# Eleven score batches in place of fourteen in the mixer of a two-layer trunk, with another order of masks, splits and drains

## The diff under test

Query tile 0 has only 128 keys, so its 4-head batches were 512 score columns wide. Now all eight heads of it form one batch of 1024 columns, as the 4-head batches of query tile 1 have; the batches go from fourteen to eleven. The value products of a batch group follow in four places of the loop in place of seven and one behind it, the two DSA sums go to separate columns, and the last batch is weighed inside the loop. In steps 0 and 2 the mask of batch k + 2 stands ahead of the weighing of batch k + 1. Unit 13 is split ahead of the loop, and in step 1 the split stands ahead of the mask. A round of the indexer's top-k moves forward. In the projections the two parts of a unit's split stand between the drains.

The diff, with unchanged lines and two small helpers (`slot_of` gives way to the table `SLOT`) left out:

```diff
@@ -83,21 +83,21 @@
...
-def _nsa(qt):
-    return [("sel", qt, 0), ("sel", qt, 1), ("win", qt, 0), ("win", qt, 1), ("cmp", qt, 0)]
-
-
-BATCHES = _nsa(0) + _nsa(1) + [("dsa", qt, g) for qt in range(2) for g in range(2)]
+BATCHES = [
+    ("sel", 0, 0), ("win", 0, 0), ("cmp", 0, 0),
+    ("sel", 1, 0), ("sel", 1, 1), ("win", 1, 0), ("win", 1, 1), ("cmp", 1, 0),
+    ("dsa", 0, 0), ("dsa", 1, 0), ("dsa", 1, 1)]
 NB = len(BATCHES)
...
-VALUE_GROUPS = [(0, 1), (2, 3), (4,), (5, 6), (7, 8), (9,), (10, 11), (12, 13)]
-VALUES_AT = {1: 0, 3: 1, 4: 2, 6: 3, 8: 4, 9: 5, 11: 6}
+VALUE_GROUPS = [(0,), (1,), (2,), (3, 4), (5, 6), (7,), (8,), (9, 10)]
+VALUES_AT = {2: (0, 1, 2), 4: (3,), 7: (4, 5), 10: (6, 7)}
 GROUP_END = {("nsa", 0): 3, ("nsa", 1): 6, ("dsa", 0): 7, ("dsa", 1): 8}
 NG = len(VALUE_GROUPS)
-SLOT_FREE = {5: 1, 7: 2, 10: 4, 12: 5}
+SLOT = {0: 0, 1: 1, 3: 2, 4: 3, 5: 0, 6: 1, 8: 2, 9: 0, 10: 1}
+SLOT_FREE = {5: 1, 6: 2, 8: 4, 9: 5}
 LEAD = 2
@@ -110,7 +110,8 @@
...
 def heads_of(b):
-    return 8 if BATCHES[b][0] == "cmp" else 4
+    kind, qt, _ = BATCHES[b]
+    return 4 if kind != "cmp" and qt else 8
@@ -377,7 +371,8 @@
...
-        strip_sums = TO[:, :, 0:P].rearrange("p a (k i) -> p a k i", k=4)
+        def strip_sums(col):
+            return TO[:, :, col : col + P].rearrange("p a (k i) -> p a k i", k=4)
@@ -788,7 +783,8 @@
...
                     act.wait_ge(values_done, l * NG + GROUP_END[branch, tok])
-                    act.activation(by_strips(dst, ks, tok), strip_sums, ACT.Copy).then_inc(t_hi_done, 1)
+                    col = P if (branch, tok) == ("dsa", 1) else 0
+                    act.activation(by_strips(dst, ks, tok), strip_sums(col), ACT.Copy).then_inc(t_hi_done, 1)
@@ -858,6 +854,7 @@
...
                     kcT[:, 0:N_CMP], turn_bank("cmpo")[:, 0:N_CMP], ACT.Copy, scale=0.5).then_inc(kc_done, 1)
+                split(l, at, 13)
                 exps(1)
@@ -869,7 +866,8 @@
...
                     c, tok = Z_CHUNKS + k // 2, k % 2
-                    split(l, at, 2 * c + 1 + tok)
+                    if k:
+                        split(l, at, 2 * c + 1 + tok)
                     drain_gate(c, tok)
@@ -877,15 +875,15 @@
...
                             )
-                    if k in (5, 10):
-                        split_o("nsa", k // 10, ychi, 0)
+                    if k in (3, 8):
+                        split_o("nsa", k // 8, ychi, 0)
                     if k + LEAD < NB:
...
                 split_o("dsa", 0, xhi, 4)
+                split_o("dsa", 1, xhi, 4)
                 split(l, at, 26)
                 split(l, at, 27)
-                split_o("dsa", 1, xhi, 4)
                 split(l, at, 28)
@@ -942,9 +940,9 @@
...
-            def split(l, at, u):
+            def split(l, at, u, *parts):
                 n = at + u
-                for part in range(PARTS):
+                for part in parts or range(PARTS):
@@ -1209,17 +1207,17 @@
...
                             then(dve.tensor_tensor(f, f, gate, ALU.mult))
-                    own = cmp_probs if kind == "cmp" else probs[:, slot_of(b), :]
+                    own = cmp_probs if kind == "cmp" else probs[:, SLOT[b], :]
                     turned = cmp_probsT if kind == "cmp" else own
...
-                def split_o(n_hi, tok, dst_hi, dst_lo, ks):
+                def split_o(n_hi, tok, dst_hi, dst_lo, ks, col=0):
...
                     dve.tensor_tensor(
-                        by_strips(dst_lo, ks, tok), strip_sums, by_strips(dst_hi, ks, tok).bitcast(F32), ALU.subtract
+                        by_strips(dst_lo, ks, tok), strip_sums(col), by_strips(dst_hi, ks, tok).bitcast(F32), ALU.subtract
                     ).then_inc(o_drained, 1)
@@ -1280,6 +1278,7 @@
...
                 dve.tensor_tensor(hid_t, hid_t, hid_v, ALU.mult).then_inc(gelu_inner, 1)
+                topk_round()
                 split(l, at, 11)
@@ -1305,38 +1305,47 @@
...
                     c, tok = Z_CHUNKS + k // 2, k % 2
-                    weigh(k + 1)
-                    if k in (6, 8):
+                    if k in (0, 2):
+                        mask_and_max(k + LEAD)
+                    if k + 1 < NB:
+                        weigh(k + 1)
+                    if k == 1:
+                        split(l, at, 2 * c + 1 + tok)
+                    if k == 6:
                         topk_round()
-                    if k == 8:
                         selection_bias()
-                    if k + LEAD < NB:
+                    if k not in (0, 2) and k + LEAD < NB:
                         mask_and_max(k + LEAD)
-                    split(l, at, 2 * c + 1 + tok)
-                    if k in (5, 10):
-                        split_o(3 + k // 10, k // 10, ychi, yclo, 0)
+                    if k > 1:
+                        split(l, at, 2 * c + 1 + tok)
+                    if k in (3, 8):
+                        split_o(3 + k // 8, k // 8, ychi, yclo, 0)
+                split(l, at, 25, 0)
                 gated(0, 1, 0, 0)
-                split_o(5, 0, xhi, xlo, 4)
+                split(l, at, 25, 1)
                 gated(0, 1, 0, 1)
-                weigh(13)
+                split_o(6, 0, xhi, xlo, 4)
+                split_o(6, 1, xhi, xlo, 4, P)
                 gated(0, 1, 1, 0)
-                split(l, at, 25)
+                split(l, at, 26, 0)
                 gated(0, 1, 1, 1)
-                split(l, at, 26)
+                split(l, at, 26, 1)
                 gated(1, 2, 0, 0)
-                split(l, at, 27)
+                split(l, at, 27, 0)
                 gated(1, 2, 0, 1)
-                split_o(6, 1, xhi, xlo, 4)
+                split(l, at, 27, 1)
                 gated(1, 2, 1, 0)
-                split(l, at, 28)
+                split(l, at, 28, 0)
                 gated(1, 2, 1, 1)
-                split(l, at, 29)
+                split(l, at, 28, 1)
...
                 gated(2, 0, 0, 0)
+                split(l, at, 29, 0)
                 gated(2, 0, 0, 1)
+                split(l, at, 29, 1)
                 split(l, at, 30)
@@ -1655,7 +1664,7 @@
...
                     keys = {"sel": kswT[:, 0, :], "win": kswT[:, 1, :], "cmp": kcT, "dsa": kdT}[kind]
-                    pairs = range(4) if kind == "cmp" else range(2 * g, 2 * g + 2)
+                    pairs = range(4) if heads_of(b) == 8 else range(2 * g, 2 * g + 2)
                     scores(b + 2, SC, qT, keys, pairs, qt, keys_of(b))
@@ -1668,9 +1677,10 @@
...
                         pe.wait_ge(dsa_v_in, (l + 1) * 16 * 16)
-                    opens = {0: 0, 3: 1, 6: 2, 7: 3}
-                    if opens.get(n):
-                        pe.wait_ge(o_drained, l * 4 + opens[n])
+                    opens = (0, 3, 6, 7)
+                    if n in (3, 6):
+                        pe.wait_ge(o_drained, l * 4 + n // 3)
+                    col = P if n == 7 else 0
                     for kk in range(1 if kind == "cmp" else 4 * (qt + 1)):
@@ -1684,12 +1694,15 @@
...
                                     }[kind]
-                                    slot, w = slot_of(group[0]), P * (qt + 1)
-                                    p = probs[rows, slot : slot + 2, 0 : 4 * w].rearrange(
-                                        "p g (h e k) -> p g h e k", h=2, e=2)[:, :, :, grp, STRIP * kk : STRIP * (kk + 1)]
+                                    slot, keys = SLOT[group[0]], slice(STRIP * kk, STRIP * (kk + 1))
+                                    if qt:
+                                        p = probs[rows, slot : slot + 2, :].rearrange(
+                                            "p g (h e k) -> p g h e k", h=2, e=2)[:, :, :, grp, keys]
+                                    else:
+                                        p = probs[rows, slot, :].rearrange("p (h e k) -> p h e k", h=4, e=2)[:, :, grp, keys]
                                 ins = pe.matmul(
-                                    TO[grp * HD : (grp + 1) * HD, a, 0:P], v, p, start=n in opens and kk == 0, stop=True,
-                                    skip_group_check=True)
+                                    TO[grp * HD : (grp + 1) * HD, a, col : col + P], v, p, start=n in opens and kk == 0,
+                                    stop=True, skip_group_check=True)
                     ins.then_inc(values_done, 1)
@@ -1792,8 +1805,8 @@
...
                         turn("qd1", pairs_of(C_QD, [2, 3]))
-                    if k in VALUES_AT:
-                        strip_values(VALUES_AT[k])
+                    for n in VALUES_AT.get(k, ()):
+                        strip_values(n)
                     if k + LEAD < NB:
@@ -1810,7 +1823,6 @@
...
                 project(0, 1, ybhi, yblo, 0)
-                strip_values(7)
                 project(1, 0, ychi, yclo, 0)
...
                 pe.wait_ge(o_drained, l * 4 + 4)
```

(2 more changed lines are left out.)

## The computation

```python
def masked_softmax(s, mask):
    return jax.nn.softmax(jnp.where(mask, s.astype(jnp.float32), NEG), axis=-1)
# DSA: 8 heads, one shared key and value head of 64, keys chosen by an indexer (top 64)
s = jnp.einsum('bqhd,bqkd->bhqk', qb, kg); p = masked_softmax(s, ...)
o = jnp.einsum('bhqk,bqkd->bqhd', p, vg)
# NSA: 8 heads in 2 groups, compressed (15 keys), selected and window (256 keys), gated
o = gb[..., 0:1] * o_c + gb[..., 1:2] * o_s + gb[..., 2:3] * o_w
# behind them
merged = g_a * (y_a @ proj_a) + g_b * (y_b @ proj_b) + g_c * (y_c @ proj_c)
x = x + merged @ w_out
```

## Where the time went without the edit

| | |
|---|---|
| median of 3 runs | 1193.72 us (1193.70 to 1193.79) |
| profiled execution: its own time | 1193.9 us |
| profiled execution: span | 1192.1 us |
| granted TensorE clock, mean | 0.998 |
| TensorE products busy | 1178.6 us, 99% |
| VectorE busy | 979.6 us, 82% |
| ScalarE busy | 618.4 us, 52% |
| GpSimd busy | 72.7 us, 6% |
| chain that ended last: TensorE, VectorE, issue, ScalarE | 89%, 7%, 2%, 1% |

### Profiler output for the unedited kernel

One profiled execution on the slowest core, in us unless ns is written; L12 is line 12 of the kernel. 1 busy time (PEld: TensorE's weight loads), 2 busy tenths in 40 slices (PEclk: granted clock), 3 DMA queues, 4 the chain that ended last, 5 costly groups with the idle time before them and its releaser, 6 DMA issues.

```text
span 1192.1 us, 18934 instructions
## 1 busy us (share of the span) xinstructions
PE 1178.6 (99%) x6442; PEld 967.4 (81%) x6442; DVE 979.6 (82%) x2137; ACT 618.4 (52%) x1045; POOL 72.7 (6%) x151
## 2 busy tenths in 40 slices
PE   8999999999999999999999999999999999999997
PEld 6888888887778888888888888888877788888886
DVE  7988887587979698889788898775779796988886
ACT  6544446556664454444464444465566645444443
POOL 5300000430000000000000000024100000000000
PEclk9999999999999999999999999999999999999999
DMA  9654554562445455555555555535544354655543
GB/s 375 230 189 182 192 195 158 187 195 96 175 146 184 169 202 201 178 208 179 208 221 202 204 183 211 187 145 186 162 151 143 142 212 146 229 191 206 205 180 143
DMA packets 37143, 223.53 MB, mean 188 GB/s; under 512 B 6752, under 2 KB 9440, under 8 KB 11232
## 3 DMA queue, kind: packets, MB, share of 16 engines
q1 hardware_dynamic: 35360, 216.36, 50.7%
q10 hardware_dynamic: 1696, 6.43, 1.5%
q0 software_dynamic: 32, 0.00, 0.0%
HBM read 218.58 MB, written 1.05 MB: 184 GB/s over the span
## 4 chain that ended last, share of the span: by engine, by line
PE 89%; DVE 7%; issue 2%; ACT 1%; DMA 0%; DVEq 0%; ACTq 0%
PE G L1417 22%; PE G L1418 21%; PE G L1419 21%; DVE wlo L960 4%; PE TO L1417 3%; PE TO L1419 3%; PE TO L1418 3%; PE SC L1417 3%; PE SC L1419 3%; PE SC L1418 3%; PE SC L1643 2%; PE TO L1690 1%; PE TO L1433 1%; PE TO L1633 1%; DVE gates L1241 1%
## 5 line engine op out<-in xcount | busy, mean ns | idle before, releaser
L960 DVE TENSOR_TENSOR wlo<-raw,whi 128x1024 fp32r<-128x1024 f32 x395 | 467.9, 1226 | 100.0 <-ACT whi L584 98.3
L584 ACT ACTIVATE whi<-raw 128x1024 fp32r<-128x1024 f32 x395 | 396.2, 1053 | 256.8 <-PE G L1419 139.1
L1417 PE MATMUL G<-whi,xhi 128*128 128x512 f32 x1184 | 464.6, 392 | 1.7 <-DVE gates L1241 1.0
L1418 PE MATMUL G<-wlo,xhi 128*128 128x512 f32 x1184 | 458.2, 387 | 0.0
L1419 PE MATMUL G<-whi,xlo 128*128 128x512 f32 x1184 | 458.1, 387 | 0.0
L1417 PEld LDWEIGHTS G<-whi,xhi 128*128 128x128 f32 x1184 | 222.8, 188 | 53.9 <-issue 3.3
L1419 PEld LDWEIGHTS G<-whi,xlo 128*128 128x128 f32 x1184 | 222.8, 188 | 46.1
L1418 PEld LDWEIGHTS G<-wlo,xhi 128*128 128x128 f32 x1184 | 223.0, 188 | 42.9
L1054 DVE STREAM_TRANSPOSE shared_q<-shared_q 32x128 f32<-32x128 f32 x640 | 193.7, 303 | 8.3
L656 ACT ACTIVATE shared_q<-G,stat 128x256 f32<-128x256 f32 x88 | 41.8, 475 | 78.3 <-PE G L1419 75.7
L770 ACT ACTIVATE probs<-sm,stat 128x128 f32<-128x128 f32 (+1 forms) x96 | 42.6, 445 | 52.4 <-DVE stat L1194 52.4
(11 more groups left out here) (204 smaller groups left out, 974.6 us busy)
## 6 DMA issues: line engine op xcount, KB each, us to landing
raw<-stream SPq DMA_DIRECT2D x200, 1024.0 KB, 4.8
gates<-w_in ACTq DMA_DIRECT2D x2, 2048.0 KB, 8.8
z<-z SPq DMA_DIRECT2D x32, 64.0 KB, 4.3
x<-x_in SPq DMA_DIRECT2D x4, 256.0 KB, 5.9
raw<-stream SPq DMA_DIRECT2D x2, 512.0 KB, 5.4
small<-small_in ACTq DMA_DIRECT2D x2, 414.5 KB, 3.2
const<-const_in SPq DMA_DIRECT2D x1, 690.0 KB, 11.8
z<-zkv SPq DMA_DIRECT2D x32, 16.0 KB, 2.3
```

The lines of the kernel that those rows point to most:

```text
L584: act.activation(whi[s][:, c], raw[s][:, c], ACT.Copy).then_inc(hi_done, 1)
L960: dve.tensor_tensor(wlo[s][:, c], raw[s][:, c], whi[s][:, c].bitcast(F32), ALU.subtract).then_inc(lo_done, 1)
L1417: pe.matmul(o, ahi, bhi, start=first, stop=False)
L1418: pe.matmul(o, ahi, blo, start=False, stop=False)
```

## Expected

TensorE's nearly unbroken stream of products was taken to set the time. Per layer, gains of about 2.8 us against a cost of 3.1 us gave net +0.3 us, +0.6 us in both: 1194.3 us, range 1190.2 to 1198.0 us.

## Measured

New time over old: 1.0028, so close to no change.

The changed kernel takes 1197.19 us (median of 9 runs, 1196.10 to 1198.11) against 1193.72 us before (9 runs, 1193.40 to 1194.27). The ratio is 1.0028, with a 95% interval from 1.0019 to 1.0036: slower by 3.5 us. The profiled execution took 1197.19 us, its span is 1195.4 us. The changed kernel also scatters over 2.0 us where the old one scatters over 0.9 us.

A forecast was written before the change was run, and what follows sets the result against it.

The forecast's parts named there:

- The sum from rows of the old kernel: VectorE's queue from batch 4's scores to the first part of unit 16, in loop step 2 and after: 12.4 us.
- So it stands for about 2.9 us: Middle of chunk 4: TensorE waits for unit 16, about 2.9 us of the 3.1 us cost per layer.
- Three sets of scores fewer: Score products: one set of twice the columns costs less than two narrow ones, gaining 0.4 us each, 1.2 us per layer.
- Values in four stretches in place of eight: Value products of a layer: fewer separate stretches on TensorE should gain 0.5 us.
- The projections: TensorE's pause while the last batch is weighed between drains goes, and unit parts are interleaved: gain 0.65 us per layer.
- Two short waits for second units: TensorE's two short waits for the second unit of a chunk: a gain of 0.4 us per layer.
- Two tight places, chunks 8 and 10: Chunks 8 and 10 of a layer: tight places that add 0.2 us to the cost.
- The strongest other side: VectorE reaches step 3 early enough, gains of about 2.5 us per layer stand almost alone: 1189.5 us; no separate chance.

## Afterwards

### Why the forecast held its range and missed the size

The forecast was 1194.3 us, a slowing of 0.6 us; the change made the kernel slower by 3.5 us, from 1193.72 to 1197.19. The time lies inside the range of 1190.2 to 1198.0 us, but no slowing by over 0.2% was thought likeliest, and one has come.

**The main cause of the outcome** is one call. In loop step 2 VectorE masks batch 4 ahead of weighing batch 3. It stands idle for 4.19 us for scores that do not exist yet, and delivers the first part of weight unit 16 12.3 us after it begins the mask, while TensorE comes for it after 9.5. TensorE is idle for 2.71 us in the middle of chunk 4 (the products of loop step 4), in both layers. With that order alone put back the kernel took 1190.36 us, faster than before by 3.3 us: the rest of the change is a gain. The call costs 2.0 us per layer by the pause itself, and 1.6 us each time the clock falls behind it.

**The pause was forecast in place and size.** The sum from rows of the old kernel, mask 1.57, weigh 2.88, split 2.27, weigh 2.88, mask 1.57 and a part of 1.2 us, came to 12.4 us, and the trace shows 12.3; the forecast pause of 2.9 us is there too, as two starts are 3.10 us apart in place of 0.23. With the 1.57 us of one mask taken from this sum the idle fell by 1.6 us, to 1.09, and the kernel took 1193.39 us.

**The step that failed** is "So it stands for about 2.9 us", which took the pause's length for its whole price and put what the clock does behind it at nothing. In the profile the granted clock is 0.50 from 306.1 to 309 us, behind the pause in layer 0, and five starts there are 0.42 to 0.43 us apart in place of 0.23. A mixer with this fall took 1.6 us more than one with the same pause and no fall (207.44 against 205.88 us). With the pause filled by twelve products of no use the clock stayed at 1.00 and the kernel took 1194.25 us. The medians differ by 2.9 us, and by 3.2 us on another chip, where the changed kernel took 1197.70 and a version with the idle cut to 1.58 us took 1194.46 us. Of the 3.3 us that the changed kernel's profiled span is longer than before, one fall is 1.6 us, what the two layers lose beside it 1.0 us, and 0.65 us lies ahead of the first mixer, which no run explains. The Trainium skill, "TensorE: Matmul & The Clock Gate" (Part 1), says that TensorE's clock is halved when it has been idle and that products of 512 columns then start 426.7 ns apart; the trace agrees, with 0.42 to 0.43 us.

**The rest of the sum.** The gains were forecast at 2.8 us per layer, and the two traces give about 3.1, otherwise divided:

- Three sets of scores fewer: forecast 1.2 us. The sets themselves take 3.18 us in place of 3.79, and three crossings between unit products and others, each 0.2 us (a start 0.33 us apart and one 0.32, in place of 0.23), fall away: 1.2 us.
- Values in four stretches in place of eight: forecast 0.5 us, in the traces 10.03 us before and 9.23 after (the one at half clock taken as 2.02): 0.8 us.
- The projections: forecast 0.65 us, and the start that was 0.90 us behind the last (the row below, from the kernel before) is 0.23 behind it now, 0.67 us. The forecast named two reasons for it, the last batch's weighing gone from there and the parts interleaved. With the parts put together again 0.5 us of it came back in each layer, so the interleaving does most. It also delays a drain behind it, which gives back 0.3 us per layer that was not foreseen.
- Two short waits for second units: forecast 0.4 us. That of chunk 6 is gone, 0.2 us; that of chunk 4, as much again, is now a part of the long pause.
- Two tight places, chunks 8 and 10: forecast as a cost of 0.2 us, in the trace about 0.45 (starts 0.32 and 0.37 us apart at the second units, and 0.34 behind each, in place of 0.23).

```profile
386.12 0.50 PE L1417 MATMUL G<-whi,xhi 128*128 128x512 f32 x1 [0.51 <-DVE gates L1241]
```

Without a fall a layer of the changed kernel takes 0.15 us more than before in the mixer and 0.36 us more behind it, about 0.5 us where 0.3 was forecast. That the version with twelve products came within 0.1 us of the forecast is in part luck: its profile is 0.34 us shorter than the old one ahead of the first mixer, where nothing was changed.

**The strongest other side**, 1189.5 us if VectorE were not late, came near with the order of step 2 put back: 1190.36 us, with 0.71 us of idle per layer left of the pause. Its own sum does not hold, though: gains of 2.5 us in each of two layers alone would give 1188.7 us, and what the other 0.8 us are was not said.

What stays open: why the clock falls behind the same pause in one layer (layer 0 in both profiles) and not in the other of one execution. That the slower executions of the changed kernel have two falls is read from their mean clock and their time, and not seen; only executions with one fall were profiled. On the second chip five executions of it fell into two at 0.997 and 0.998 and three at 0.995 that took 1.6 to 2.7 us longer. Of the first nine executions four took 1196.10 to 1196.34 us at 0.997 or 0.998, and four 1197.57 to 1198.11 us at 0.995 or 0.996; the profiled one, 1197.19 us at 0.998 with one fall, stands between.

### What to carry to other kernels

When TensorE never pauses, read every reordering on the engine that feeds it as a queue: from the event that the moved call waits for, add what stands between it and the next thing TensorE needs. A call that waits for TensorE's own output belongs behind the work whose input is there already, even where both must be done. Price a pause of TensorE by its length and by what the clock does behind it, and look for the spread of the times: a kernel that scatters more than the old one may have a pause long enough for the clock to fall.

### What the runs showed of the hardware

- A single idle of 2.7 us in a TensorE that was otherwise busy for hundreds of microseconds is followed by half clock in some executions and layers. Of four such pauses in two profiles two had it. Idles of 0.71, 1.09 and 1.58 us, in both layers of the profiles that have them, had none.
- The slow stretch does not begin with the pause or at its end. The products ran at full pace for about 1.3 us behind it (304.65 to 305.91 us), and the granted clock was 0.50 from 306.1 to 309 us.
- One such fall made a mixer 1.6 us longer (207.44 and 207.41 us with it, 205.88 and 205.81 us without).
- Products whose result nobody reads, put in the place of the pause, made the kernel 2.9 us faster.
